# Weighted sum of the index heads: from diagonal fp32 matmuls on TensorE to multiplies and adds on GpSimd

## The chip, the core and the metric

One core of a Trainium2 chip. The metric is the device time of the whole program in microseconds, as the median of the runs; lower is better. Engines are named as the profile names them: PE (TensorE matmul), PEld (its weight load), DVE (VectorE), ACT (ScalarE), POOL (GpSimd), SP (SyncE, which issues the DMAs). SBUF is the on-chip memory, PSUM the banks that PE writes.

## The reference

One inference step of a one-layer encoder on 2048 prompt positions and 64 sample positions. The part that matters here is the sparse attention. For each query an index score is computed for every key from eight small heads, the best k keys are kept, and attention runs over those:

```
s = einsum('bthd,bsd->bths', qi, ki)                 # 8 index heads, 32 dims each
score = einsum('bth,bths->bts', wi, relu(s))         # weighted sum over the 8 heads
score = where(visible, score, -inf)
top_val, top_idx = top_k(score, top_k)               # 256 kept (144 in the sample block)
... softmax attention over the chosen keys, 8 heads in 2 groups ...
```

Around it stand an input projection, a pooling mixer, cross-attention into 256 memory tokens (4 heads), an output projection, and a gated feed-forward with a short causal convolution. All data are fp32.

## The kernel before

The program runs as phases with a barrier between them: memory keys, projection, attention (`phase_attend`), and twice mix and feed-forward. The change touches `phase_attend` alone, which stands from about 572 to 1778 us of the trace.

**Blocks and heads.** `phase_attend` walks 17 blocks of queries: 0 to 15 are prompt blocks of 128 rows, block n with 128(n+1) keys; block 16 is the sample block, 64 rows and 576 keys. The keys of a block are cut in equal segments of at most 512 columns: one segment for blocks 0 to 3, two for 4 to 7, three for 8 to 11, four for 12 to 15, two for 16; 42 segments and 17,984 columns in all. A block has nine heads: 0 to 7 over its own keys, 8 (L907, L908) over the memory tokens. The order of each engine's queue is written out by hand, one head after the other (`slots()`).

**Three blocks at once.** While block n's heads run, the index scores of block n+2 are computed and the key choice ("pick") of block n+1 is made. Per head of block n the queues hold, in this order:

- PE: logits of the next head, two matmuls (L920, L921) per segment into two PSUM banks `ps_l`, with up to two index pieces behind each middle segment and the rest behind the last; then transposes of the probabilities (L933), one late index piece, and the value matmuls (L965). An index piece is one head of one segment: a raw matmul (L877) into one of two banks `ps_i`, and a matmul with a 128x128 diagonal of the head's weight (L892) that adds relu of the raw scores into the bank `ps_s`. Raw matmul i+1 is issued ahead of diagonal matmul i. In the trace each L892 matmul shows as two.
- ACT: relu of each piece from `ps_i` to one of three SBUF tiles `relu` (L1007), after a segment's eighth piece a copy of `ps_s` to `scores` (L1012), which signals `seg_kept`; then the copies of the transposed probabilities (L799) and the exponentials of the next head (L1020).
- DVE: the mask is added to each segment's logits and their maximum taken (L1174), one per segment, from PSUM; L1177 and L1178 make the negated maximum that the exponentials wait for; then two parts of the pick.
- POOL: eight diagonals per block (L862), for block n+2 once block n+1 has been summed.

A tenth of block n+2's index pieces stands at each of heads 0 to 7 of block n and the rest, about two tenths, at head 8 (`portion`).

**The pick** of block n+1 has 16 parts, two behind each of heads 0 to 7 of block n. Part 0 first waits for `seg_kept` of all segments of block n+1. Blocks 0 and 1 need none; the other fifteen (blocks 2 to 16) find the k-th score by eleven halvings. One halving is a counting pass over the whole row (L1073, with an accumulator read), a step on one column (L1076), and a step on one column with two tensor inputs (L1077):

```
st.step(dve.tensor_scalar(low_work, row, col(mids, r), None, ALU.is_gt, ALU.add, accum_out=col(counts, r)))
st.step(dve.tensor_scalar(col(back), col(counts, r), b.keep - 0.5, col(steps, r - 1), ALU.is_ge, ALU.mult))
st.step(dve.scalar_tensor_tensor(col(mids, r + 1), col(back), col(steps, r), col(mids, r), ALU.subtract, ALU.add))
```

Parts 12 to 15 make the mask with passes over the whole row, among them L1085, L1088, L1100, L1116 and L1117, and short steps between them. Part 15 ends with a load of a counter into registers (L1125).

**The feed-forward** is not changed. Its POOL instructions (L1482, L1483) are two-input tensor operations from SBUF to SBUF, and DVE works beside them; that is where the trace shows the two engines side by side.

## Time and profile before

| | us |
|---|---|
| median of 3 runs | 3713.04 (3710.76 to 3717.03) |
| span of the profiled execution | 3702.1 |
| PE busy, whole span | 3263.2 |
| DVE busy, whole span | 2260.1 |
| ACT busy, whole span | 1078.5 |
| POOL busy, whole span | 785.9 |

The page gives the profiled execution its span alone, from the first to the last instruction; the median lies 10.9 us above that span, and that distance is taken as what lies around it. The page's slices are 92.6 us long each; `phase_attend` fills slices 7 to 19. Blocks are told apart in the trace by the moment at which a block's first negated maximum is ready: blocks 2 to 7 run from 669.3 to 988.4 us, blocks 8 to 13 to 1555.5, block 14 to 1652.5, block 16 ends at about 1778.

### The profile page before, as it was taken

The page shows a single profiled execution, that of the slowest core. Times are in us where ns is not written, and L with a number is a line of the kernel's source. Part 1 is how long each engine was busy: PE and PEld are TensorE (multiplying, and loading weights), DVE is VectorE, ACT ScalarE, POOL GpSimd, SP SyncE. Part 2 cuts the span into 40 slices and gives each one's busy share as a digit, 9 for nine tenths or more (in the row PEclk, how much of TensorE's full clock was granted, in tenths as well). Part 3 has the DMA queues.
Part 4 walks back from the last instruction along what each step waited for, and adds up shares of the span by engine and source line. Part 5 has one row for each costly group of instructions (what it writes and reads, how often), then busy time and mean ns, then how long its engine had stood idle before and what let it go on. Part 6 is the DMA issues. An engine that isn't in the chain of part 4 may idle for free. (4 is left out here: it accounts for less than half of the span.)

```text
span 3702.1 us, 51508 instructions
## 1 busy us (share of the span) xinstructions
PE 3263.2 (88%) x19482; PEld 2934.2 (79%) x19482; DVE 2260.1 (61%) x4788; ACT 1078.5 (29%) x1854; POOL 785.9 (21%) x404
## 2 busy tenths in 40 slices
PE   3999985787888887888789999999979899999997
PEld 2777764566666665667689999999969899999997
DVE  5667672777777766684226656656531666666654
ACT  2222222455455544444212221221221211211221
POOL 0000002111000000000245433433214434434420
PEclk7999996999999998999889999999989899999999
DMA  4122225221111010000321111111132211111101
GB/s 138 63 93 84 76 86 151 55 55 33 49 28 28 28 28 25 14 15 13 114 86 35 57 45 34 57 45 34 33 113 75 69 35 45 57 34 45 57 11 48
DMA packets 164909, 202.67 MB, mean 55 GB/s; under 512 B 27775, under 2 KB 138660, under 8 KB 162596
## 3 DMA queue, kind: packets, MB, share of 16 engines
q1 hardware_dynamic: 164772, 200.90, 17.2%
q8 instruction: 79, 1.29, 0.1%
q14 instruction: 58, 0.48, 0.0%
HBM read 155.61 MB, written 45.25 MB: 54 GB/s over the span
## 5 line engine op out<-in xcount | busy, mean ns | idle before, releaser
L1642 DVE SCALAR_TENSOR_TENSOR ffn_gv<-ffn_up,ffn_taps,ffn_gv 128x1056 f32<-128x1056 f32 (+2 forms) x264 | 418.5, 1599 | 157.0 <-ACT ffn_gv L1595 150.6
L1663 DVE TENSOR_TENSOR feed_hT<-feed_hT,ffn_ps_d 128x352 f32<-128x352 f32 x528 | 275.3, 522 | 329.1 <-PE ffn_ps_d L1548 329.1
L1535 PE MATMUL ffn_ps_u<-feed_nhi,feed_up_hi 128*128 128x352 f32 x2112 | 459.7, 326 | 15.8 <-DVE feed_nlo L1673 11.0
L1535 PE MATMUL ffn_ps_u<-feed_nhi,feed_up_lo 128*128 128x352 f32 x2112 | 456.6, 324 | 0.0
L1535 PE MATMUL ffn_ps_u<-feed_nlo,feed_up_hi 128*128 128x352 f32 x2112 | 456.2, 324 | 0.0
L1535 PEld LDWEIGHTS ffn_ps_u<-feed_nhi,feed_up_hi 128*128 128x128 f32 x2112 | 360.9, 190 | 19.3 <-DVE feed_nlo L1673 12.4
L1548 PE MATMUL ffn_ps_d<-ffn_a_hi,ffn_down_hi 128*128 128x352 f32 x1056 | 343.9, 326 | 29.3 <-DVE ffn_a_lo L1654 24.0
L1535 PEld LDWEIGHTS ffn_ps_u<-feed_nhi,feed_up_lo 128*128 128x128 f32 x2112 | 363.8, 188 | 0.0
L1535 PEld LDWEIGHTS ffn_ps_u<-feed_nlo,feed_up_hi 128*128 128x128 f32 x2112 | 360.2, 188 | 0.0
L862 POOL TENSOR_SCALAR att_diag<-ident,keep_w 128x128 f32<-128x128 f32 (+1 forms) x136 | 79.6, 606 | 1310.7 <-PE att_ps_s L892 800.6
L1548 PE MATMUL ffn_ps_d<-ffn_a_lo,ffn_down_hi 128*128 128x352 f32 x1056 | 343.0, 325 | 0.0
L1548 PE MATMUL ffn_ps_d<-ffn_a_hi,ffn_down_lo 128*128 128x352 f32 x1056 | 342.6, 324 | 0.0
L1174 DVE CUSTOM_DVE_ANT_0 att_probs<-att_ps_l,att_mask 128x512 f32<-128x512 f32 (+10 forms) x336 | 192.7, 602 | 244.0 <-PE att_ps_l L921 237.2
L892 PE MATMUL att_ps_s<-att_relu,att_diag 128*128 128x512 f32 (+12 forms) x672 | 324.3, 568 | 16.6 <-ACT att_relu L1007 16.0
L965 PEld LDWEIGHTS att_ps_o<-att_v,att_pT 128*128 128x128 f32 x2176 | 271.1, 194 | 77.9 <-ACT att_pT L799 60.9
L965 PE MATMUL att_ps_o<-att_v,att_pT 128*128 128x128 f32 x2176 | 290.1, 281 | 24.3 <-ACT att_pT L799 20.5
L1602 ACT ACTIVATE ffn_a_hi<-ffn_gv 128x1056 fp32r<-128x1056 f32 x44 | 47.9, 1088 | 841.1 <-DVE ffn_gv L1652 841.1
L1482 POOL TENSOR_TENSOR feed_up_hi<-feed_raw_up,feed_ones 128x1024 fp32r<-128x1024 f32 x82 | 173.3, 2113 | 460.6 <-PE ffn_ps_u L1535 460.6
L799 ACT ACTIVATE att_pT<-att_ps_p 128x512 f32<-128x512 f32 (+3 forms) x370 | 182.5, 527 | 237.9 <-PE att_ps_p L933 237.6
L1073 DVE TENSOR_SCALAR_CACHE_REDUCE att_work<-att_scores,att_mids 128x384 f32<-128x384 f32 (+14 forms) x165 | 236.0, 1430 | 3.2
L1007 ACT ACTIVATE att_relu<-att_ps_i 128x512 f32<-128x512 f32 (+12 forms) x336 | 173.0, 525 | 220.7 <-PE att_ps_i L877 219.5
L1548 PEld LDWEIGHTS ffn_ps_d<-ffn_a_hi,ffn_down_hi 128*128 128x128 f32 x1056 | 200.9, 190 | 30.2 <-DVE ffn_a_lo L1654 24.5
(258 smaller groups left out, 5964.5 us busy)
## 6 DMA issues: line engine op xcount, KB each, us to landing
feed_raw_up<-in_w_up SPq DMA_DIRECT2D x44, 1024.0 KB, 4.9
scratch_sT<-proj_sT SPq DMA_DIRECT2D x16, 1472.0 KB, 5.2
ffn_raw_down<-in_w_down SPq DMA_DIRECT2D x22, 1024.0 KB, 4.9
feed_nlo<-scratch_mixT SPq DMA_DIRECT2D x16, 528.0 KB, 7.7
proj_x<-in_x_prompt SPq DMA_DIRECT2D x16, 512.0 KB, 4.7
att_qi<-scratch_sT SPq DMA_DIRECT2D x16, 512.0 KB, 3.6
att_qa<-scratch_sT SPq DMA_DIRECT2D x16, 512.0 KB, 5.2
att_qb<-scratch_sT SPq DMA_DIRECT2D x32, 256.0 KB, 5.8
```

The costliest lines, as they stand in the source:

```text
L799: ins = act.activation(dst, src, ACT.Copy)
L862: ins = pool.tensor_scalar(diag[0:b.T, b.n % 2, h, 0:b.T], ident[0:b.T, 0:b.T], keep["w8"][0:b.T, b.n, h:h + 1], None, ALU.mult)
L892: ins = pe.matmul(ps_s[0:b.T, 0:hi - lo], diag[0:b.T, b.n % 2, h, 0:b.T], relu[0:b.T, count % 3, 0:hi - lo], start=(h == 0), stop=(h == IH ...
L965: ins = pe.matmul(ps_o[0:T, P * slot:P * slot + P], pT[0:hi - lo, seq % 2, k, 0:T], values, start=first, stop=last)
L1007: act.activation(relu[0:T, i % 3, 0:hi - lo], ps_i[0:T, i % 2, 0:hi - lo], ACT.Relu).then_inc(relu_ready, 1)
L1073: st.step(dve.tensor_scalar(low_work, row, col(mids, r), None, ALU.is_gt, ALU.add, accum_out=col(counts, r)))
L1174: dve.tensor_tensor_reduce(probs[0:T, seq % 2, lo:hi], ps_l[0:T, (first + s) % 2, 0:hi - lo], mask[0:T, u, lo:hi], 1.0, -3.0e38, ALU.add, ...
L1482: st.step(pool.tensor_tensor(hi, raw, ones[:, 0:1].unsqueeze(1).broadcast_to(list(raw.shape)), ALU.mult))
L1535: ins = pe.matmul(ps_u[:, half, s, 0:SUB], a[:, q, k, :], b[:, k, SUB * s:SUB * s + SUB], start=(k == 0 and n == 0), stop=(k == KC - 1 and ...
L1548: ins = pe.matmul(ps_d[:, j % 2, 0:SUB], a[:, e, P * c:P * c + P], b[:, e, SUB * s:SUB * s + SUB], start=(e == 0 and n == 0), stop=(e == 1 ...
L1642: ins = dve.scalar_tensor_tensor(gv[:, half, lo:hi], up[:, lo + shift + j - 2:hi + shift + j - 2], taps[:, 2 * j + half, e:e + 1], gv[:, h ...
L1663: dve.tensor_tensor(at, at, ps_d[:, j % 2, 0:SUB], ALU.add).then_inc(partial_read[j % 2], 1)
```

## The change

The diagonals, the matmuls with them and the bank `ps_s` are gone. ACT writes relu of four heads of a segment side by side into one of three tiles of 4 x 512 columns. POOL multiplies each tile in place by the four weights (`weigh`), adds the first tile to the second (this signals `paired`), adds the upper two heads to the lower two, and adds the last two into `scores`, which signals `seg_kept`. Raw index scores have three banks in place of two. ACT no longer copies scores; before it begins a tile it waits until POOL is done with what the tile held three groups ago. SP reloads the index queries once the raw scores have used them. The semaphore lists follow from that and are left out here.

```diff
--- before.py
+++ after.py
...
-        diag = m.sb("diag", [P, 2, IH, P])
-        relu = m.sb("relu", [P, 3, 512])
+        relu = m.sb("relu", [P, RING, 4, 512])
...
-        ps_i, ps_s, ps_l = m.ps("ps_i", [P, 2, 512]), m.ps("ps_s", [P, 512]), m.ps("ps_l", [P, 2, 512])
+        ps_i, ps_l = m.ps("ps_i", [P, 3, 512]), m.ps("ps_l", [P, 2, 512])
...
-                    sp.wait_ge(seg_summed, segs_before[n - 1])
+                    sp.wait_ge(raw_scores, IH * segs_before[n - 1])
...
         @block.gpsimd
         def _(pool):
+            st = Steps(pool, pool_steps)
+
+            def weigh(b, s, half):
+
+                w = b.segs[s][1] - b.segs[s][0]
+                group = 2 * (segs_before[b.n] + s) + half
+                at = relu[0:b.T, group % RING, :, 0:w]
+                pool.wait_ge(relu_ready, 4 * group + 4)
+                weights = keep["w8"][0:b.T, b.n, 4 * half:4 * half + 4].unsqueeze(2).broadcast_to([b.T, 4, w])
+                st.step(pool.tensor_tensor(at, at, weights, ALU.mult))
+                return at
+
             for b in BLOCKS:
-                if b.n >= 2:
-                    pool.wait_ge(seg_summed, segs_before[b.n - 1])
-                for h in range(IH):
-                    ins = pool.tensor_scalar(diag[0:b.T, b.n % 2, h, 0:b.T], ident[0:b.T, 0:b.T], keep["w8"][0:b.T, b.n, h:h + 1], None, ALU.mult)
-                ins.then_inc(diag_ready, 1)
+                for s, (lo, hi) in enumerate(b.segs):
+                    first_four, last_four = weigh(b, s, 0), weigh(b, s, 1)
+                    pool.tensor_tensor(last_four, first_four, last_four, ALU.add).then_inc(paired, 1)
+                    pool.wait_ge(paired, segs_before[b.n] + s + 1)
+                    st.step(pool.tensor_tensor(last_four[:, 0:2], last_four[:, 0:2], last_four[:, 2:4], ALU.add))
+                    if s == 0 and b.n >= 2:
+                        pool.wait_ge(scores_taken, b.n - 1)
+                    pool.tensor_tensor(scores[0:b.T, b.n % 2, lo:hi], last_four[:, 0], last_four[:, 1], ALU.add).then_inc(seg_kept, 1)
+            pool.wait_ge(seg_kept, segs_before[-1])
...
-            def raw_index(b, i):
-
-                if i == 0:
-                    pe.wait_ge(qi_loaded[b.n % 2], 16 * (b.n // 2 + 1))
-                    pe.wait_ge(diag_ready, b.n + 1)
-                lo, hi = b.segs[i // IH]
-                count = IH * segs_before[b.n] + i
-                if count >= 2:
-                    pe.wait_ge(relu_ready, count - 1)
-                keys = keep["kisT"] if b.sample else kiT
-                pe.matmul(ps_i[0:b.T, count % 2, 0:hi - lo], qi[:, b.n % 2, i % IH, 0:b.T], keys[:, lo:hi],
-                          start=True, stop=True).then_inc(raw_scores, 1)
-
             def index_pieces(b, numbers):
 
                 for i in numbers:
                     if i == 0:
-                        raw_index(b, 0)
-                    if i + 1 < IH * len(b.segs):
-                        raw_index(b, i + 1)
-                    h, count = i % IH, IH * segs_before[b.n] + i
+                        pe.wait_ge(qi_loaded[b.n % 2], 16 * (b.n // 2 + 1))
                     lo, hi = b.segs[i // IH]
-                    if h == 0:
-                        pe.wait_ge(seg_kept, segs_before[b.n] + i // IH)
-                    pe.wait_ge(relu_ready, count + 1)
-                    ins = pe.matmul(ps_s[0:b.T, 0:hi - lo], diag[0:b.T, b.n % 2, h, 0:b.T], relu[0:b.T, count % 3, 0:hi - lo],
-                                    start=(h == 0), stop=(h == IH - 1))
-                    if h == IH - 1:
-                        ins.then_inc(seg_summed, 1)
+                    count = IH * segs_before[b.n] + i
+                    if count >= 3:
+                        pe.wait_ge(relu_ready, count - 2)
+                    keys = keep["kisT"] if b.sample else kiT
+                    pe.matmul(ps_i[0:b.T, count % 3, 0:hi - lo], qi[:, b.n % 2, i % IH, 0:b.T], keys[:, lo:hi],
+                              start=True, stop=True).then_inc(raw_scores, 1)
...
                 for piece in portion(b, part):
                     i, s = IH * segs_before[b.n] + piece, piece // IH
                     lo, hi = b.segs[s]
+                    group = i // 4
                     act.wait_ge(raw_scores, i + 1)
-                    act.activation(relu[0:T, i % 3, 0:hi - lo], ps_i[0:T, i % 2, 0:hi - lo], ACT.Relu).then_inc(relu_ready, 1)
-                    if piece % IH == IH - 1:
-                        act.wait_ge(seg_summed, segs_before[b.n] + s + 1)
-                        if s == 0 and b.n >= 2:
-                            act.wait_ge(scores_taken, b.n - 1)
-                        act.activation(scores[0:T, b.n % 2, lo:hi], ps_s[0:T, 0:hi - lo], ACT.Copy).then_inc(seg_kept, 1)
+                    if i % 4 == 0 and group >= RING:
+                        before = group - RING
+                        act.wait_ge((paired, seg_kept)[before % 2], before // 2 + 1)
+                    act.activation(relu[0:T, group % RING, i % 4, 0:hi - lo], ps_i[0:T, i % 3, 0:hi - lo], ACT.Relu).then_inc(relu_ready, 1)
```

PE, one head of block 10 (three segments of 470, 470 and 468 columns, index pieces of block 12, 416 columns). Before:

```order
1802 L920 MATMUL att_ps_l<-att_kT,att_qa 128x470
1803 L921 MATMUL att_ps_l<-att_kT,att_qb 128x470
1804 L920 MATMUL att_ps_l<-att_kT,att_qa 128x470
1805 L921 MATMUL att_ps_l<-att_kT,att_qb 128x470
1806 L877 MATMUL att_ps_i<-att_kiT,att_qi 128x416
1807 L892 MATMUL att_ps_s<-att_relu,att_diag 128x416
1808 L877 MATMUL att_ps_i<-att_kiT,att_qi 128x416
1809 L892 MATMUL att_ps_s<-att_relu,att_diag 128x416
1810 L920 MATMUL att_ps_l<-att_kT,att_qa 128x468
1811 L921 MATMUL att_ps_l<-att_kT,att_qb 128x468
1812 L933 MATMUL att_ps_p<-ident,att_probs 128x128 x8
1813 L877 MATMUL att_ps_i<-att_kiT,att_qi 128x416
1814 L892 MATMUL att_ps_s<-att_relu,att_diag 128x416
```

and now, where the lines of the same source are L893 (raw index scores), L919 and L920 (logits), L932 and L964:

```order
1573 L919 MATMUL att_ps_l<-att_kT,att_qa 128x470
1574 L920 MATMUL att_ps_l<-att_kT,att_qb 128x470
1575 L919 MATMUL att_ps_l<-att_kT,att_qa 128x470
1576 L920 MATMUL att_ps_l<-att_kT,att_qb 128x470
1577 L893 MATMUL att_ps_i<-att_kiT,att_qi 128x416 x2
1578 L919 MATMUL att_ps_l<-att_kT,att_qa 128x468
1579 L920 MATMUL att_ps_l<-att_kT,att_qb 128x468
1580 L932 MATMUL att_ps_p<-ident,att_probs 128x128 x8
1581 L893 MATMUL att_ps_i<-att_kiT,att_qi 128x416
1582 L964 MATMUL att_ps_o<-att_v,att_pT 128x128 x4
1583 L932 MATMUL att_ps_p<-ident,att_probs 128x128 x3
```

The three L892 rows of the head are gone and nothing has taken their place; the raw matmuls stand where they stood, two of them next to each other.

POOL, the whole of the attention phase before (with the rows of the phases beside it):

```order
14 L856 UNCONDITIONAL_BRANCH
15 L862 ISA
16 L862 TENSOR_SCALAR att_diag<-ident,keep_w 128x128 x128
17 L862 TENSOR_SCALAR att_diag<-ident,keep_w 64x64 x8
18 L694 UNCONDITIONAL_BRANCH
```

and now a part of it, from the second segment of block 11 on:

```order
104 L867 TENSOR_TENSOR att_relu<-att_relu,keep_w 128x2048 x2
105 L873 TENSOR_TENSOR att_relu<-att_relu 128x2048
106 L875 TENSOR_TENSOR att_relu<-att_relu 128x1024
107 L878 TENSOR_TENSOR att_scores<-att_relu 128x512
108 L867 TENSOR_TENSOR att_relu<-att_relu,keep_w 128x2048 x2
109 L873 TENSOR_TENSOR att_relu<-att_relu 128x2048
110 L875 TENSOR_TENSOR att_relu<-att_relu 128x1024
111 L878 TENSOR_TENSOR att_scores<-att_relu 128x512
112 L867 TENSOR_TENSOR att_relu<-att_relu,keep_w 128x4x416 x2
```

136 instructions of 128 columns become 210, five per segment, of four, four, four, two and one times the segment's width.

## Rows read from the trace of the kernel before

**Rows 1.** The page, section 1: busy us (share of the span) xinstructions.
```profile
PE 3263.2 (88%) x19482; PEld 2934.2 (79%) x19482; DVE 2260.1 (61%) x4788; ACT 1078.5 (29%) x1854; POOL 785.9 (21%) x404
```

**Rows 2.** Stretches: length; PE, PEld, DVE, ACT, POOL busy; clock; DMA share, GB/s.
```profile
669.30:988.40 319.10, 262.21 (x1508) 203.55 (x1508) 251.52 (x794) 159.84 (x371) 28.31 (x46) 0.96 0.18 48
988.40:1555.50 567.10, 487.90 (x2737) 371.93 (x2736) 394.82 (x952) 276.80 (x526) 26.72 (x48) 0.96 0.10 27
1555.50:1652.50 97.00, 81.29 (x521) 63.68 (x520) 77.48 (x169) 42.87 (x79) 0.00 (x0) 0.93 0.08 21
```

**Rows 3.** The same stretches, line L892 alone: length; PE, PEld busy; clock; DMA.
```profile
669.30:988.40 319.10, 98.90 (x220) 40.67 (x220) 0.96 0.18 48
988.40:1555.50 567.10, 181.07 (x354) 65.11 (x353) 0.96 0.10 27
1555.50:1652.50 97.00, 13.03 (x35) 3.49 (x34) 0.93 0.08 21
```

**Rows 4.** DVE waits (us, times, longest): 602 to 1654 us; then the three stretches.
```profile
DVE att_idle L1106 <- issue: 42.2, 12, 3.8
...
DVE att_probs L1174 <- PE att_ps_l L921: 25.3, 19, 4.7
...
DVE att_probs L1174 <- PE att_ps_l L921: 130.2, 68, 9.5
...
DVE att_probs L1174 <- PE att_ps_l L921: 13.4, 13, 6.1
```

**Rows 5.** Timeline (start us, length us): DVE in a head of block 10.
```profile
1184.02 0.65 DVE L1174 CUSTOM_DVE_ANT_0 att_probs<-att_ps_l,att_mask 128x468 f32<-128x468 f32 x1 [0.80 <-PE att_ps_l L921]
```

**Rows 6.** POOL instructions of the feed-forward by line: ns min/median/max.
```profile
L1482 POOL TENSOR_TENSOR ffn_down_hi<-ffn_raw_down,feed_ones x22: 3602/3602/4616, 1965.7 to 3618.7; 128x2048 fp32r<-128x2048 f32 x22
...
L1483 POOL TENSOR_TENSOR feed_up_lo<-feed_raw_up,feed_up_hi x82: 2340/2407/3304, 1951.7 to 3574.4; 128x1024 fp32r<-128x1024 f32 x82
L1483 POOL TENSOR_TENSOR ffn_down_lo<-ffn_raw_down,ffn_down_hi x22: 4598/4610/5513, 1970.4 to 3622.4; 128x2048 fp32r<-128x2048 f32 x22
```

**Rows 7.** Timelines of POOL, then DVE, at 2240 us.
```profile
2239.64 3.60 POOL L1482 TENSOR_TENSOR ffn_down_hi<-ffn_raw_down,feed_ones 128x2048 fp32r<-128x2048 f32 x1 [18.65 <-PE ffn_ps_d L1548]
2243.32 4.61 POOL L1483 TENSOR_TENSOR ffn_down_lo<-ffn_raw_down,ffn_down_hi 128x2048 fp32r<-128x2048 f32 x1
...
2239.96 3.30 DVE L1637 COPY ffn_up<-feed_hist 128x2 f32 x1
2243.29 5.74 DVE L1642 SCALAR_TENSOR_TENSOR ffn_gv<-ffn_up,ffn_taps,ffn_gv 128x1056 f32<-128x1056 f32 x1
```

**Rows 8.** Two DVE lines of the feed-forward: ns min/median/max.
```profile
L1637 DVE COPY ffn_up<-feed_hist x132: 154/170/3325, 1945.5 to 3638.6; 128x2 f32 x120, 128x2 f32<-128x2 f32 x12
...
L1642 DVE SCALAR_TENSOR_TENSOR ffn_gv<-ffn_up,ffn_taps,ffn_gv x264: 274/1252/5744, 1952.4 to 3647.0; 128x992 f32<-128x992 f32 x88, 128x1056 f32<-128x1056 f32 x44
```

**Rows 9.** Timelines of POOL and DVE at 2009 us, then at 805 us.
```profile
2007.96 1.90 POOL L1482 TENSOR_TENSOR feed_up_hi<-feed_raw_up,feed_ones 128x1024 fp32r<-128x1024 f32 x1 [5.30 <-PE ffn_ps_u L1535]
...
2008.88 0.52 DVE L1663 TENSOR_TENSOR feed_hT<-feed_hT,ffn_ps_d 128x352 f32<-128x352 f32 x1 [0.98 <-PE ffn_ps_d L1548]
...
805.22 0.60 POOL L862 TENSOR_SCALAR att_diag<-ident,keep_w 128x128 f32<-128x128 f32 x1 [45.55 <-PE att_ps_s L892]
...
805.24 0.15 DVE L1178 TENSOR_SCALAR att_neg<-att_neg 128x1 f32<-128x1 f32 x1
```

**Rows 10.** Timelines of ACT, then DVE: last relu and pick, turnover to block 10.
```profile
1148.04 0.60 ACT L1007 ACTIVATE att_relu<-att_ps_i 128x512 f32<-128x512 f32 x1 [1.28 <-PE att_ps_i L877]
...
1159.57 1.75 DVE L1064 TENSOR_REDUCE att_low<-att_scores 128x1 f32<-128x1536 f32 x1
```

**Rows 11.** DVE by line and shape, 602 to 1654 us: count, busy us, mean ns.
```profile
L1077 DVE SCALAR_TENSOR_TENSOR att_mids<-att_back,att_steps,att_mids 128x1 f32<-128x1 f32 x140 | 30.8, 220 | 4.9
...
L1085 DVE TENSOR_SCALAR att_work<-att_scores,att_bound 128x2048 f32<-128x2048 f32 x1 | 1.3, 1287 | 0.0
```

**Rows 12.** The counting pass of the halvings, L1073: ns min/median/max.
```profile
L1073 DVE TENSOR_SCALAR_CACHE_REDUCE att_work<-att_scores,att_mids x165: 602/1412/2348, 635.7 to 1710.3; 128x384 f32<-128x384 f32 x11, 128x512 f32<-128x512 f32 x11, 128x640 f32<-128x640 f32 x11, 128x768 f32<-128x768 f32 x11
```

5 lines of the change are left out of this document (3 added, 2 removed).

## The prediction

> **What bounds the kernel now.** I read four views in this order. First the busy time by engine [rows 1]: PE is busy for 88% of the span and DVE for 61%, which reads as a kernel bound by PE. That is an average over phases. The change touches only the attention phase, so I read that phase by stretches [rows 2]. In blocks 2 to 7 PE is busy 262.2 of 319.1 us and DVE 251.5, nearly the same. In blocks 8 to 13 it is 487.9 of 567.1 against 394.8. In block 14, which has the light index work of the sample block beside it, DVE is busy 77.5 of 97.0 us.
>
> Busy time of DVE understates its load. The third view is what DVE waits for [rows 4]. In blocks 2 to 7 it waits for logits only 25.3 of 319.1 us, in blocks 8 to 13 130.2 of 567.1, in block 14 13.4 of 97.0. A part of its idle time is its own: at the end of a pick it loads a counter, and stands 42.2 us in 12 such places, about 3.5 us each. In blocks 2 to 7 busy time, waits and six such places make 251.5 + 25.3 + 21 = 298 of 319 us; the rest is gaps between short steps. So DVE sets the pace in blocks 2 to 7 and nearly does in blocks 8 to 13. Fourth, one head of block 10 [rows 5]: DVE waits once in it, 0.80 us, for the third segment's logits. All that PE can give back in the attention phase is what DVE waits for: 25.3 + 130.2 + 13.4 = 169 us in these stretches, and some 20 us before them.
>
> **What is removed from PE.** The diagonal matmuls are busy 98.9, 181.1 and 13.0 us in the three stretches [rows 3]. This is not the gain. The DVE waits it stands behind are the cap, and not all of them go: a mask instruction must free a bank of `ps_l` before the next logits can be written. Block 14 shows the rest that stays: with 13.0 us of diagonal matmuls in place of the 30 us of an average block of 8 to 13 (181.1 / 6), DVE still waits 13.4 us. I leave two thirds of that in each of the six shorter blocks, 9 us, and get 130 - 53 = 77 us back there. In blocks 2 to 7 I take two thirds of 25, 17 us. Block 14 gives 3, the start 3. Sum: **100 us gained**.
>
> The other removals are cheap. ACT loses 42 copies; it is busy 276.8 of 567.1 us [rows 2], so they are hidden, and their place on the path is taken by POOL, below. The third bank of `ps_i` lets PE run a piece further ahead; after the change PE is not the bound, so I give it nothing. SP's reload of index queries goes out earlier than before, and is needed two blocks later: nothing. At the start the 16 diagonals go and two small segments come (128 and 256 columns), both ahead of the key loads: nothing.
>
> **What POOL has to do.** 2048 columns of multiply take 3.60 us, 1024 of them 1.90 [rows 6, 9]; the subtract with two full inputs takes 4.60 for 2048 and 2.34 for 1024 [rows 6]. So a multiply costs 0.19 us and 1.67 ns a column, an add 0.1 us and 2.2 ns. A segment of 512 is two multiplies of 3.60, adds of 4.60, 2.35 and 1.22, in all 15.4 us. Over the 17,984 columns there are 8 columns of multiply and 7 of add each: 240 + 277 us, with the fixed parts 545 us, 533 without blocks 0 and 1. The longest stream, block 15's four segments, is 61.5 us beside block 13, which takes 109.5: POOL keeps up, at a share near one half. That it is hidden by time does not make it free.
>
> **What it does to DVE, the step that decides.** At 2239.96 us DVE issues a copy of two columns while a POOL instruction runs. It takes 0.17 us by the median of its line and here 3.30: it ends with the POOL instruction. The next, an operation with two SBUF inputs, meets the next POOL instruction of 4.61 us and takes 5.74, where the median of its line is 1.25 [rows 7, 8]. On the other side, L1663, which has one input from PSUM, takes 0.52 us inside a POOL instruction, and so does L1178 (one column, one tensor input), 0.15 us [rows 9]. So instructions with two SBUF inputs, and one-input ones in the form that runs at twice the rate (L1085: 1287 ns for 2048 columns, where L1073 takes up to 2348 [rows 11, 12]), wait for the end of POOL's instruction, whatever their own length.
>
> The Trainium skill says the same of a mechanism (SBUF — State Buffer, "Who interferes with whom"): the port pair is an exclusive lock held for a whole instruction, and a DVE instruction with one SBUF input outside the 2-port modes is not concerned. By that rule, which speaks against this change, L1073 stays free; no row here shows L1073 beside POOL.
>
> In one pick I count 25 such instructions: ten L1077; five long ones (L1085, L1088, L1100, L1116, L1117); ten short ones on 1 to 12 columns. The mask instructions L1174 read PSUM and are free. L1077 never met POOL before (its 140 calls take 220 ns on average [rows 11]), so its wait is estimated. If it falls at a random moment, it waits POOL's busy share times the mean rest of an instruction, the sum of squares over twice the sum. For a 512 segment that rest is 54 / 30.8 = 1.76 us, for 384 columns 1.34; over the blocks 1.53. The share is 533 us over the 1050 us from 604 to 1654 plus the some 150 us of this forecast, 0.44. So 0.67 us each. Bounds: zero (no wait) and 3.3 us (the copy at 2240 us). I take 0.67, since POOL's instructions are known in length and number. Blocks 1 to 13 carry 13 picks: 13 x 25 x 0.67 = 218 us; block 14's pick has POOL beside it for 18 of 97 us, 5 us. DVE has no slack to hide it where the picks run. **223 us lost.**
>
> **The new wait.** Part 0 of a pick waits for `seg_kept`, now signalled by POOL. Behind it in DVE's queue stand the masks of the next heads, for which PE waits in turn. Before, the last relu ended at 1148.64 us and the pick began at 1159.57, a distance of 10.9 us [rows 10]. POOL needs, from the last relu of a 512 segment, 3.60 + 4.60 + 2.35 + 1.22 and gaps of 0.1, 12.1 us, and PE's relief moves the pick some 2 us nearer: 3.2 us late. Segments are mostly narrower and the distances like this one, so I take 2.3 us for 13 turnovers: **30 us lost**. Bounds: 0 and 13 x 5. The ring of three tiles lets ACT run a segment ahead of POOL, whose share is a half: nothing.
>
> **Sum.** -100 + 223 + 30 = +153 us on the profiled 3702.1, which is 3855; the median lies 10.9 above the span, so 3713 + 153 = **3866 us**.
>
> **Rivals.**
> - *Only the long instructions wait* (the one-column steps slip through between two accesses). For it: L1178 took no harm. Against: the two-column copy did. Then 5 x 13 x 0.7 = 46 + 5 lost, 30 lost, 100 gained: -19 us, 3694. With no contention at all, 100 - 30 gives 3643. The point from which the sign turns: a mean wait of 0.2 us per instruction. These end on the other side. Chances 0.08 and 0.03.
> - *POOL meets DVE more often than at random.* At 2240 us the instruction behind the freed copy lost to POOL's next one [rows 7]. If the steps L1073 or L1076 are held too, or steps in a row each lose a whole POOL instruction, each of the 150 halving steps pays once more: 150 x 0.67 = 100 us more, 3966. Chance 0.14.
> - *The score stream is too late and POOL sets the pace.* It would need a share near 1; it is one half. It is in the upper tail.
> - *PE slows*: its granted clock was 0.96 and 0.93 [rows 2], with PE busy 86% and 84% of those stretches. With PE idle more often it could fall toward the lower level in places; PE then is not the bound, so 0 to 40 us, inside the range.
> - *The terms nearly cancel*, within 0.2% of before: 0.03.
>
> **How the numbers follow.** The forecast as summed has 0.70, with the wait per instruction between 0.45 and 0.95 us and the relief between 70 and 150 us: 3770 to 3945. The rival above has 0.14, those below 0.11, near no change 0.03, and 0.02 is left for times above all of these. The range takes in the forecast and most of the rival above, and leaves out the gains: 3750 to 3975. A change of 0.2% is about what a measurement of this kernel can tell. Slower by more: 0.86; within: 0.03; faster: 0.11.
>
> **What the changed profile would show.** Right: L1077 with a mean near 0.9 us and a maximum above 3; L1174 unchanged at 0.6; L1073 unchanged; POOL busy some 540 us more less 80 for the diagonals; DVE's waits for logits down to about 90 us; a wait of DVE for POOL's final add before L1064; blocks 2 to 7 longer by some 20% and blocks 12 and 13 hardly. Wrong: L1077 at 0.22 us throughout, or L1073 stretched, or POOL instructions in the attention phase far from 1.67 and 2.2 ns a column (the weights are broadcast along the columns, which no row shows with four heads), which scales the whole term.

## The result and the profile after

The changed kernel takes 3886.57 us (median of 4 runs, 3879.28 to 3890.3) against 3711.9 us: a ratio of 1.0465 (95% interval 1.0449 to 1.048), 175 us slower. The forecast was 3866, and 153 us slower.

The page of the changed kernel, busy time of each engine (us, share of the span, instructions), to be set beside [rows 1]:

```profile
PE 3148.8 (81%) x18810; PEld 2918.6 (75%) x18810; DVE 2433.8 (63%) x4788; ACT 1057.7 (27%) x1812; POOL 1259.8 (32%) x478
```

PE has lost 114 us of busy time. DVE has gained 174 us with the same 4788 instructions, and POOL 474. The span grew from 3702.1 to 3888.5.

The same blocks as in [rows 2], with their new borders (length; PE, PEld, DVE, ACT, POOL busy; granted clock; DMA):

```profile
687.20:1079.70 392.50, 230.60 (x1290) 200.11 (x1291) 308.35 (x794) 153.45 (x357) 178.43 (x70) 0.80 0.14 38
1079.70:1739.10 659.40, 414.05 (x2383) 357.56 (x2382) 506.28 (x952) 264.90 (x505) 313.12 (x110) 0.80 0.09 23
1739.10:1846.30 107.20, 75.85 (x485) 65.12 (x484) 80.62 (x169) 42.33 (x78) 24.94 (x11) 0.87 0.07 19
```

Blocks 2 to 7 grew by 73.4 us, 8 to 13 by 92.3, 14 by 10.2. PE's granted clock fell from 0.96 to 0.80 in the first two. Another 10.9 us of the span's growth lie ahead of the attention phase, in code that is unchanged, and are chance: the phase begins at 571.7 us in this trace of the kernel before and at 575.8 to 582.5 in all others, those of the kernel before with additions too. The 10.9 us by which the median lay above the profiled span, which the section on the time before took for what lies around the span, are mostly such chance as well: in the runs whose span is known the time lies 1.8 us above it (2.7 in one). The attention phase itself, from its first instruction to its last, grew from 1206.8 to 1386.1 us, by 179.3.

DVE's waits (us in total, times, longest): two rows from 600 to 1850 us, then the logits' row of each of the three stretches, against [rows 4]:

```profile
DVE att_probs L1172 <- PE att_ps_l L920: 161.2, 108, 7.4
...
DVE att_failed L1060 <- POOL att_scores L878: 38.7, 11, 5.8
...
DVE att_probs L1172 <- PE att_ps_l L920: 37.7, 16, 4.9
...
DVE att_probs L1172 <- PE att_ps_l L920: 85.0, 69, 7.4
...
DVE att_probs L1172 <- PE att_ps_l L920: 15.2, 14, 5.1
```

The waits for logits fell only from 168.9 to 137.9 us over blocks 2 to 14, and from 189.1 to 161.2 with the blocks ahead of them. A new wait of 38.7 us stands in 11 turnovers.

**Where DVE's time went.** By line and shape (count, busy us, mean ns; then idle time), 600 to 1850 us; and by line with ns min/median/max:

```profile
L1075 DVE SCALAR_TENSOR_TENSOR att_mids<-att_back,att_steps,att_mids 128x1 f32<-128x1 f32 x140 | 120.3, 859 | 4.9
L1172 DVE CUSTOM_DVE_ANT_0 att_probs<-att_ps_l,att_mask 128x512 f32<-128x512 f32 x52 | 34.6, 690 | 33.9 <-PE att_ps_l L920 33.2
...
L1075 DVE SCALAR_TENSOR_TENSOR att_mids<-att_back,att_steps,att_mids x150: 210/220/4612, 654.6 to 1902.2; 128x1 f32<-128x1 f32 x140, 64x1 f32<-64x1 f32 x10
...
L1071 DVE TENSOR_SCALAR_CACHE_REDUCE att_work<-att_scores,att_mids x165: 603/1412/2347, 653.7 to 1902.4; 128x384 f32<-128x384 f32 x11, 128x512 f32<-128x512 f32 x11, 128x640 f32<-128x640 f32 x11, 128x768 f32<-128x768 f32 x11
...
L1165 DVE TENSOR_SCALAR att_neg<-att_neg x17: 160/1231/3031, 636.7 to 1959.5; 128x4 f32<-128x4 f32 x16, 64x4 f32<-64x4 f32 x1
```

L1075, which stood in [rows 11] as L1077 with a mean of 220 ns, now has 859, from 210 to 4612. The counting pass L1071, L1073 in [rows 12], is unchanged within 1 ns, though 84 of its 165 calls start while a POOL instruction runs. The mask instruction on 512 columns is at 690 ns. L1165, the 128x4 negation for the memory head, reaches 3031.

The timeline of DVE, then of POOL (start us, length us), in a head of block 10 shows it happening:

```profile
1330.15 1.28 DVE L1075 SCALAR_TENSOR_TENSOR att_mids<-att_back,att_steps,att_mids 128x1 f32<-128x1 f32 x1
1331.47 1.81 DVE L1071 TENSOR_SCALAR_CACHE_REDUCE att_work<-att_scores,att_mids 128x1536 f32<-128x1536 f32 x1
...
1333.57 1.67 DVE L1075 SCALAR_TENSOR_TENSOR att_mids<-att_back,att_steps,att_mids 128x1 f32<-128x1 f32 x1
...
1339.76 0.22 DVE L1075 SCALAR_TENSOR_TENSOR att_mids<-att_back,att_steps,att_mids 128x1 f32<-128x1 f32 x1
...
1328.45 2.96 POOL L867 TENSOR_TENSOR att_relu<-att_relu,keep_w 128x1664 f32<-128x1664 f32 x1 [5.75 <-ACT att_relu L1010]
1331.49 3.73 POOL L873 TENSOR_TENSOR att_relu<-att_relu 128x1664 f32<-128x1664 f32 x1
```

L1075 at 1330.15 ends at 1331.43, within 0.03 us of the end of the POOL multiply (1328.45 + 2.96 = 1331.41). The L1071 that follows at 1331.47 runs 1.81 us inside a POOL add of 3.73 us and is not delayed: POOL has begun that add at 1331.49. The next L1075 at 1333.57 again ends with the POOL instruction, at 1335.24. The third, at 1339.76, meets no POOL instruction and takes 0.22. In the whole trace 54 stretched calls of L1075 start inside a POOL instruction, and each ends 0.01 to 0.02 us after it.

To count this I took, for each DVE instruction of the attention phase, its duration above the median of the same line and shape in the kernel before, and summed: **172 us held**, of which L1075 89.5, L1165 18.3, and the other lines of the pick 64. With that the growth of each stretch adds up, in us:

| | held | late scores | change of logit waits | sum | measured |
|---|---|---|---|---|---|
| blocks 2 to 7 | 56.4 | 4.7 | +12.4 | 73.5 | 73.4 |
| blocks 8 to 13 | 110.4 | 25.9 | -45.2 | 91.1 | 92.3 |
| block 14 | 3.0 | 5.2 | +1.8 | 10.0 | 10.2 |

### The profile page after: what moved, and what is told of

The parts are those of the page before. It is cut to its first block and busy times, and to the rows that moved or that the text cites. A ratio compares the mean times of both kernels' runs of the same rounds, so it can differ in the third digit from the quotient of the medians.

```text
span 3888.5 us, 50278 instructions
## 1 busy us (share of the span) xinstructions
PE 3148.8 (81%) x18810; PEld 2918.6 (75%) x18810; DVE 2433.8 (63%) x4788; ACT 1057.7 (27%) x1812; POOL 1259.8 (32%) x478
## 5 line engine op out<-in xcount | busy, mean ns | idle before, releaser
L867 POOL TENSOR_TENSOR att_relu<-att_relu,keep_w 128x2048 f32<-128x2048 f32 (+12 forms) x84 | 257.9, 3070 | 1227.0 <-ACT att_relu L1010 1226.7
L1533 PE MATMUL ffn_ps_u<-feed_nhi,feed_up_hi 128*128 128x352 f32 x2112 | 459.8, 326 | 15.5 <-DVE feed_nlo L1671 11.0
L964 PE MATMUL att_ps_o<-att_v,att_pT 128*128 128x128 f32 x2176 | 335.6, 308 | 138.7 <-ACT att_pT L799 109.8
L964 PEld LDWEIGHTS att_ps_o<-att_v,att_pT 128*128 128x128 f32 x2176 | 301.1, 216 | 179.5 <-ACT att_pT L799 152.7
L1533 PEld LDWEIGHTS ffn_ps_u<-feed_nhi,feed_up_hi 128*128 128x128 f32 x2112 | 361.2, 190 | 18.9 <-DVE feed_nlo L1671 12.4
L919 PE MATMUL att_ps_l<-att_kT,att_qa 128*128 128x512 f32 (+9 forms) x320 | 154.6, 483 | 250.6 <-DVE att_peaks L1172 179.9
L1172 DVE CUSTOM_DVE_ANT_0 att_probs<-att_ps_l,att_mask 128x512 f32<-128x512 f32 (+10 forms) x336 | 193.3, 602 | 209.4 <-PE att_ps_l L920 205.2
L919 PEld LDWEIGHTS att_ps_l<-att_kT,att_qa 128*128 128x128 f32 x320 | 71.6, 224 | 288.9 <-DVE att_peaks L1172 212.8
L1071 DVE TENSOR_SCALAR_CACHE_REDUCE att_work<-att_scores,att_mids 128x384 f32<-128x384 f32 (+14 forms) x165 | 236.0, 1430 | 3.2
L932 PE MATMUL att_ps_p<-ident,att_probs 128*128 128x128 f32 (+2 forms) x1264 | 220.1, 316 | 21.2 <-ACT att_probs L1018 12.0
```

The lines of the kernel that those rows point to most:

```text
L867: st.step(pool.tensor_tensor(at, at, weights, ALU.mult))
L919: pe.matmul(out, qa[:, u, h, 0:T], keys[:, h // GQ, lo:hi], start=True, stop=False)
L932: ins = pe.transpose(ps_p[0:width, e, P * i:P * i + T], src, ident[0:T, 0:T])
L964: ins = pe.matmul(ps_o[0:T, P * slot:P * slot + P], pT[0:hi - lo, seq % 2, k, 0:T], values, start=first, stop=last)
L1172: dve.tensor_tensor_reduce(probs[0:T, seq % 2, lo:hi], ps_l[0:T, (first + s) % 2, 0:hi - lo], mask[0:T, u, lo:hi], 1.0, -3.0e38, ALU.add, ...
L1533: ins = pe.matmul(ps_u[:, half, s, 0:SUB], a[:, q, k, :], b[:, k, SUB * s:SUB * s + SUB], start=(k == 0 and n == 0), stop=(k == KC - 1 and ...
```

## The experiments

Each was run beside the kernel before on the same chip (3713.6 to 3714.6 us there, against 3711.9 beside the changed kernel; differences to the changed kernel are uncertain by these 2 to 3 us). Theory A is the prediction's: DVE is held until a POOL instruction ends, in certain forms only. Experiments 1 to 5 ask whether that is the cause, 6 to 8 what the relief of PE is worth, and 9 to 11 whether a cure exists.

**1. The one-column step in another form.**

```diff
-st.step(dve.scalar_tensor_tensor(col(mids, r + 1), col(back), col(steps, r), col(mids, r), ALU.subtract, ALU.add))
+st.step(dve.tensor_scalar(col(mids, r + 1), col(back), col(steps, r), col(mids, r), ALU.subtract, ALU.add))
```

> The changed kernel with one edit: the last step of each halving on DVE (L1075 in the changed kernel, 150 instructions on one column) takes its third value as a second per-partition scalar in place of a second tensor input; the arithmetic is the same. Lock theory (a DVE instruction with two SBUF tensor inputs waits for the end of POOL's running instruction): its held time of 89.5 us goes from DVE's queue, a part of it comes back at later two-input instructions; 3800 to 3835 us against 3886.6. Rival (PE's lower granted clock and the late scores cost the time, the stretched steps fall into slack): under 15 us changes, 3870 or more. A third case, that a scalar operand waits as well: no change and the new form stretched to the same 4.6 us.

Measured: 3794.29 us, ratio 1.0219 (1.0202 to 1.0236), 92 less than the changed kernel and 6 below the expected range. The line in its trace:

```profile
L1075 DVE TENSOR_SCALAR att_mids<-att_back,att_steps,att_mids x150: 264/273/276, 650.4 to 1803.7; 128x1 f32<-128x1 f32 x140, 64x1 f32<-64x1 f32 x10
```

Its maximum is 276 ns under the same POOL stream, and 71 of the 150 calls start inside a POOL instruction: one tensor input and two pointer scalars (columns read once per partition) are never held here. 90 us of held time are left in the other lines, which had 83: little of the wait moved on to them. DVE's waits for logits fell too, from 205.2 to 183.4 us over the phase, which the expectation had not counted. The form costs 0.05 us more per call where POOL is idle, some 8 us in 150 calls.

**2. The same POOL work in shorter instructions.** The multiply and the first add are cut by columns into four pieces, the second add into two.

```diff
-                st.step(pool.tensor_tensor(at, at, weights, ALU.mult))
+                for p, q in cuts(w):
+                    st.step(pool.tensor_tensor(at[:, :, p:q], at[:, :, p:q], weights[:, :, p:q], ALU.mult))
```

> The changed kernel with each of POOL's large instructions cut by columns into four (the second add into two), the same work in 14 instructions a segment in place of 5, each waited for. Lock theory: what DVE waits is the rest of one instruction, so the mean rest falls from about 1.5 to about 0.5 us and DVE's 172 us of held time to 60 to 80, while POOL's busy time grows by some 40 us; 3775 to 3810 us. Rival (what counts is the share of time that POOL is at work, or the bandwidth it takes): no gain, 3880 to 3920 since POOL has more to do. PE-clock theory: 3870 to 3900.

Measured: 3799.98 us, 1.0236 (1.0216 to 1.0256). The step, here L1088:

```profile
L1088 DVE SCALAR_TENSOR_TENSOR att_mids<-att_back,att_steps,att_mids x150: 210/220/1270, 648.7 to 1797.7; 128x1 f32<-128x1 f32 x140, 64x1 f32<-64x1 f32 x10
```

POOL is busier (644.8 against 542.2 us from 600 to 1850) and holds DVE less, 81 in place of 172 us: POOL's busy time alone does not set the price, the length of its instructions does too. L1088 is still hit 53 times, but for 1270 ns at most and 29 us in all. The scores come later, 59.8 us of waits in place of 38.7.

**3. No multiplies.** The weights are left out of the scores; other keys are chosen, and the cost of ties changes (below).

```diff
-                st.step(pool.tensor_tensor(at, at, weights, ALU.mult))
```

> The changed kernel without POOL's two multiplies per segment: the eight heads are summed unweighted, so other keys are chosen; all else is done. POOL loses 258 of its 474 us in this phase. Lock theory: per 512-column segment the sum of squared lengths falls from 54 to 28, so held time from 172 to about 90, and the wait for the last add from 39 to about 10; 3775 to 3800 us. PE-clock theory: no gain beyond the 30 us of the earlier scores, 3855 or more. The choice of other keys can change how often the tie path is taken, by a few us.

Measured: 3710.36 us, 0.999 (0.998 to 1.0), 65 us under the expected range. Held time is 72 us and late scores 8.5, with POOL busy 308.5 us from 600 to 1850. The waits for logits are 187.1 us over the phase, 18 less than in the changed kernel, and some 24 us have another cause: the two picks that need a second pass over ties in the changed kernel (for blocks 7 and 13, made during blocks 6 and 12) no longer do. Experiment 7's partner below gives the size of that, 3714 - 3690.

**4. The kernel before with POOL's stream beside it.** The same multiplies and adds, released by the same relus, run on a tile that nobody reads. PE, ACT and the scores are as before.

```diff
+                    for half in range(2):
+                        pool.wait_ge(relu_ready, IH * (segs_before[b.n] + s) + 4 * half + 4)
+                        st.step(pool.tensor_tensor(tiles[half], tiles[half], weights, ALU.mult))
+                    st.step(pool.tensor_tensor(tiles[1], tiles[0], tiles[1], ALU.add))
```

> The kernel before, unchanged in its results, with one addition: POOL runs the changed kernel's five instructions per segment on a scratch tile, started by the same relu signals; nobody waits for them. The diagonals of a block are made one block earlier in POOL's queue so that they are not late. Lock theory: the stream alone costs most of the change's loss although it delivers nothing and PE has all its work: 3711.9 plus 100 to 170 us, 3810 to 3880, with the one-column step of L1077 stretched to a maximum above 3 us. Rival (the new chain PE, ACT, POOL, DVE and the idle PE cost the time): within 30 us of before, under 3745.

Measured: 3853.3 us, 1.0374 (1.0356 to 1.0391), 140 us more than before. 153 us were held, and the step L1077 (L1099 in this kernel) reaches 3926 ns. The stream alone, without any of the change's other parts and with all of PE's work in place, makes most of the loss.

**5. The same with the step of experiment 1.**

> The kernel before, with POOL's stream of multiplies and adds run beside it on a tile that nobody reads, and the step L1077 with pointer scalars. Against the same kernel with the two-input step (3853): theory A expects 3775 to 3800, since 64 us were held in that step; theory B, the wait moves on to the instruction behind the step, expects 3840 or more.

Measured: 3809.87 us, 1.0256 (1.0237 to 1.0274): 43 us less than experiment 4, 10 to 35 short of what A expected and far below B's 3840. Held time fell by 60 us, 153 to 93. Of the 17 us between, 8 are the slower form and the rest is waits: DVE waits 234.3 us for logits over the phase, 11 more than the 223.4 of experiment 4.

**6, 7. What PE's relief is worth.** In both, POOL works on two columns in all but the last add, so most of the weighted sum is left out. The second has a copy in place of the relu as well.

```diff
-                st.step(pool.tensor_tensor(at, at, weights, ALU.mult))
+                st.step(pool.tensor_tensor(at[:, :, 0:2], at[:, :, 0:2], weights[:, :, 0:2], ALU.mult))
...
-                    act.activation(relu[...], ps_i[...], ACT.Relu)
+                    act.activation(relu[...], ps_i[...], ACT.Copy)
```

> The changed kernel with POOL's first four instructions of each segment on 2 columns each and only the last add whole: the score is the unweighted sum of two heads, so other keys are chosen. PE is relieved of all diagonal matmuls and POOL holds almost nothing, so this measures what the relief of PE is worth by itself. Forecast's term (100 us relief): 3613 plus some 5 us held, about 3620. What the changed trace hints (DVE's waits for logits fell only from 189 to 161 us while PE's granted clock fell from 0.96 to 0.80): 3660 to 3690. Up to 25 us less in either case if no row needs the second tie pass. If held time and late scores were not the change's cost, it stays above 3800.

Measured: 3694.71 us, 0.9943 (0.9926 to 0.996). This does not give the relief as it stands. Zero scores tie, and one pick (its last slot, in block 1, lasts 66.7 us in place of 8.5) took the long path; the lines of 31 rounds in its trace, 671 to 741 us:

```profile
L1149 DVE MAX8 att_top<-att_work 128x8 f32<-128x384 f32 x31 | 17.4, 561 | 11.7 <-DVE att_work L1151 11.5 <-DVE att_work L1145 0.2
L1151 DVE MATCH_REPLACE8 att_work<-att_top,att_work 128x384 f32<-128x384 f32 x31 | 16.8, 543 | 0.0
```

That is +58 us, against -24 for the two passes that fell away. So a pair without ties was run, and its partner is the kernel before with the same copy:

> Relief of PE without POOL's cost and without ties: as the kernel in which POOL works on two columns per instruction except in the last add, but with a copy in place of the relu, so that no scores are exactly zero and no pick takes the long path for ties. The products with the weights and most sums are left out. To be set against the kernel before with the same copy in place of the relu. If the relief is 100 us as forecast, the two differ by 100 plus or minus 10; if it is what the filler matmuls bought back, some 60 to 80 us: this kernel 3600 to 3635.

> The kernel before with a copy in place of the relu of the index scores (the scores are then linear in the keys; nothing else is changed). It is the partner of the run above. Expected 3685 to 3715: as before, less up to 25 us where the tie passes of two picks fall away.

Measured: 3635.93 us (0.9784, 0.9766 to 0.9801) and 3690.22 us (0.9933, 0.9915 to 0.995). The relief is the difference, **54 us**, at 4 us held; 60 to 80 had been expected. By stretches, with the diagonals and then without (length; PE, PEld, DVE, ACT, POOL busy; clock):

```profile
675.00:989.00 314.00, 266.07 (x1508) 207.78 (x1508) 245.91 (x784) 160.60 (x373) 27.58 (x48) 0.95 0.18 49
989.00:1543.10 554.10, 486.88 (x2737) 371.76 (x2736) 386.59 (x942) 276.78 (x526) 26.70 (x48) 0.97 0.10 27
1543.10:1641.50 98.40, 82.69 (x520) 65.07 (x519) 77.35 (x168) 42.87 (x79) 0.00 (x0) 0.92 0.08 21
...
678.80:1008.30 329.50, 219.13 (x1290) 191.99 (x1291) 247.85 (x784) 152.88 (x357) 25.17 (x66) 0.85 0.17 45
1008.30:1496.70 488.40, 362.41 (x2384) 310.74 (x2383) 389.86 (x941) 263.44 (x505) 49.47 (x110) 0.92 0.12 31
1496.70:1591.30 94.60, 72.30 (x486) 61.66 (x484) 77.47 (x168) 42.31 (x77) 3.68 (x10) 0.90 0.08 22
```

Blocks 8 to 13 give 65.7 us and block 14 3.8, but blocks 2 to 7 *lose* 15.5 (314.0 to 329.5), with the clock at 0.85 in place of 0.95. DVE's waits for logits in blocks 2 to 7, with the diagonals and then without, account for 13.9 of them:

```profile
DVE att_probs L1174 <- PE att_ps_l L921: 29.5, 20, 4.4
...
DVE att_probs L1172 <- PE att_ps_l L920: 43.4, 17, 4.9
```

One place where they grow is the turnover from one block to the next. It is the same in the changed kernel, so its rows stand here. Timeline at the turnover from block 2 to block 3, kernel before, then the changed kernel:

```profile
711.60 2.02 PE L965 MATMUL att_ps_o<-keep_mv,att_pT 128*128 128x128 f32 x16 [2.25 <-DVE att_rows L1191]
...
714.24 0.69 DVE L1174 CUSTOM_DVE_ANT_0 att_probs<-att_ps_l,att_mask 128x512 f32<-128x512 f32 x1 [2.79 <-PE att_ps_l L921]
...
740.21 3.75 PE L964 MATMUL att_ps_o<-keep_mv,att_pT 128*128 128x128 f32 x16 [4.08 <-DVE att_rows L1189]
...
744.69 0.69 DVE L1172 CUSTOM_DVE_ANT_0 att_probs<-att_ps_l,att_mask 128x512 f32<-128x512 f32 x1 [4.63 <-PE att_ps_l L920]
```

and the granted clock (the figure behind the five engines' busy times) in PE's work ahead of the idle stretch, in that stretch and during these matmuls, kernel before, then after:

```profile
703.80:707.20 3.40, 3.40 (x9) 2.48 (x9) 1.92 (x6) 0.88 (x2) 0.00 (x0) 0.51 0.00 0
707.30:709.30 2.00, 2.00 (x13) 1.33 (x11) 0.00 (x0) 0.44 (x1) 0.00 (x0) 1.00 0.00 0
709.30:711.60 2.30, 0.05 (x1) 0.03 (x1) 1.58 (x7) 2.07 (x5) 2.15 (x4) 1.00 0.51 119
711.60:713.40 1.80, 1.80 (x17) 1.80 (x17) 0.00 (x0) 0.16 (x2) 1.80 (x4) 1.00 0.35 143
...
732.10:736.10 4.00, 3.94 (x14) 3.42 (x14) 2.17 (x7) 1.10 (x3) 0.00 (x0) 0.50 0.00 0
736.10:740.20 4.10, 0.03 (x1) 0.03 (x1) 1.58 (x7) 2.07 (x5) 3.38 (x2) 0.50 0.43 130
740.20:743.60 3.40, 3.39 (x16) 3.40 (x17) 0.00 (x0) 0.17 (x2) 3.32 (x2) 0.50 0.00 0
```

Before, PE stood idle 2.25 us, and the memory head's 16 value matmuls took 2.02 us at the full clock (1.00, 2.4 GHz). After, it stood idle 4.08, and they took 3.75 us at 0.50 (1.2 GHz). This idle stretch did not lower the clock; it was at 0.50 ahead of it. In both kernels PE had waited over 3 us for exponentials just before (to 703.55 and 732.16 us). In the kernel before it then worked for nearly 6 us, and the clock rose from 0.5 to 1.00 during that work; in the changed kernel, without the diagonals, it had 4 us of work and the clock stayed at 0.50. The logits behind them come late and DVE waits 4.63 us in place of 2.79. In experiment 7 the same 16 matmuls take 3.75 us too. Of the 17 such groups of 16, three take over 3 us in the kernel before and nine in the changed one. Over the whole phase the median of these matmuls is 421 ns, and was 275:

```profile
L965 PE MATMUL att_ps_o<-keep_mv,att_pT x272: 272/275/553, 630.1 to 1775.8; 128*128 128x128 f32 x128, 128*64 128x128 f32 x8
...
L964 PE MATMUL att_ps_o<-keep_mv,att_pT x272: 274/421/582, 643.1 to 1965.9; 128*128 128x128 f32 x128, 128*64 128x128 f32 x8
```

In blocks 2 to 7 of the clean pair these matmuls are busy 22.35 us in place of 15.93, which is about half of the 13.9 us by which the waits grow; where the other half arises was not traced.

**8. PE's work given back.** An fp32 matmul of the raw one's width stands ahead of each raw matmul, its result overwritten.

```diff
+                    pe.matmul(ps_i[0:b.T, count % 3, 0:hi - lo], ident[:, 0:b.T],
+                              keep["mv"][:, 0, :, :].rearrange("p a n -> p (a n)")[:, 0:hi - lo], start=True, stop=True)
```

> The changed kernel with an fp32 matmul of the diagonal matmul's size put ahead of every raw index matmul, into the same bank, which the raw matmul then overwrites; nobody reads it. PE has its old work back, so its granted clock should return to 0.93 or more. If the lower clock ate most of the relief: 3885 to 3925. If PE's work stood in the way as the forecast had it (100 us): 3950 to 3990. If the clock alone was the loss: below 3880.

Measured: 3947.73 us, 1.0632 (1.0614 to 1.0649), 61 more than the changed kernel though the clock rose (0.90 from 600 to 1850 us, from 0.78), and 2 under the range for the case that PE's work stood in the way as forecast. It is no measure of the relief alone: 16 of the 61 us are more held time (188 in place of 172) and 11 later scores (50.3 in place of 39.0). DVE's waits for logits rise by 30 us, from 205.2 to 234.9, nearly the 32 us by which the change had lowered them. With PE's work back, the median of the memory head's value matmuls is again that of the kernel before, and again three of the 17 groups take over 3 us:

```profile
L966 PE MATMUL att_ps_o<-keep_mv,att_pT x272: 274/275/552, 644.9 to 2019.4; 128*128 128x128 f32 x128, 128*64 128x128 f32 x8
```

**9, 10. The multiplies on ACT.** ACT scales each relu tile in place by the weight; POOL only adds. The second kernel has the one-column forms of experiment 1 in four places, the negation of L1165 as four one-column instructions, and short POOL adds.

```diff
+                    act.activation(at, at, ACT.Identity, scale=keep["w8"][0:T, b.n, h:h + 1]).then_inc(weighed, 1)
```

> The changed kernel with the weights applied by ACT: behind each relu, one piece later, ACT multiplies the previous piece in place by its head's weight; POOL only adds. Same result as the reference. Lock theory: as the kernel without weights (3710 us, held time 72 us, of which some 25 us came from a tie pass that the other keys did not need), plus what 336 more ACT instructions of 0.5 us cost, which lie mostly in ACT's idle time: 3720 to 3770. If ACT's queue becomes the pace (its relu and copies are waited for by PE): 3800 or more.

> The same, with two more edits: POOL's two larger adds cut in four and two by columns, and DVE's one-column steps with two tensor inputs, and the four-column negation of the memory heads, written as one-column steps with scalar operands. Lock theory: held time under 25 us, so 3660 to 3710, the first version at or under the kernel before. Rival: POOL's adds still make the scores late (8 to 40 us), or ACT sets the pace: 3720 or more.

Measured: 3855.85 us (1.038, 1.0362 to 1.0397) and 3824.0 (1.0293, 1.0276 to 1.031). Both are above the ranges of the theory and neither is a gain; the rival that ACT's queue is waited for came true. The held time did go down, to 92 and 11 us. In its place PE waits for ACT's copies of the transposed probabilities; PE's waits from 600 to 1850 us, ninth kernel:

```profile
PE att_ps_o L963 <- ACT att_pT L800: 242.1, 128, 3.7
```

In the changed kernel the same wait is 118.1 us, 1.2 at the longest. 336 more activations stand in ACT's queue, some of them ahead of these copies, and DVE waits 248.7 us for logits in turn, where it waited 161.2.

**11. Both cures at once.** POOL keeps the multiplies, in short pieces; DVE has the forms of the tenth kernel.

> The changed kernel with both cures at once: the step L1075 and three other one-column DVE steps take their second column as a pointer scalar, the memory head's 128x4 negation is four instructions of one column, and POOL's multiply and adds are cut by columns into four and two pieces. Theory A, DVE is held for as long as a POOL instruction runs, and only in the two-input and doubled-rate forms: held time falls from 172 us to 20 to 40, the wait for the last add rises from 39 to some 60, and the time is 3740 to 3775, below both cures alone (3794 and 3800). Theory B, POOL's traffic slows DVE whatever the length and form of the instructions: no lower than the better cure alone, 3785 or more. If POOL's stream cost nothing but the late scores, 3700.

Measured: 3773.06 us, 1.0154 (1.0136 to 1.0172), inside A's range and 21 under the better cure alone. 45 us stay held (20 to 40 expected): 25 in the five long passes of parts 12 to 15 and 20 in short steps on 8 to 12 columns, which kept their form. The late scores are now the larger term. DVE's wait for them, and one of the short steps, a one-input TENSOR_SCALAR on 8 columns (L1094 in the changed kernel, where its median is 219 ns):

```profile
DVE att_failed L1073 <- POOL att_scores L891: 61.5, 12, 7.8
...
L1107 DVE TENSOR_SCALAR att_chosen<-att_top,att_kth x15: 215/433/915, 671.7 to 1801.1; 128x8 f32<-128x8 f32 x14, 64x8 f32<-64x8 f32 x1
```

**All terms together.** Time = 3714 + held + late scores + 8 where the step has the slower form - 55 where the diagonals are gone - 24 where the two tie passes are gone + 58 where the long path is taken. The last two columns put in place of the 55 what each trace shows: how much DVE's waits for logits over the whole phase differ from the 237.2 us of the kernel before.

| kernel | held | late | sum with 55 | measured | logit waits | sum with them |
|---|---|---|---|---|---|---|
| changed kernel | 172 | 39 | 3870 | 3887 | -32 | 3893 |
| 1, scalar step | 90 | 40 | 3797 | 3794 | -54 | 3798 |
| 2, short pieces | 81 | 60 | 3800 | 3800 | -58 | 3797 |
| 3, no multiplies | 72 | 9 | 3716 | 3710 | -50 | 3721 |
| 4, before with stream | 153 | 0 | 3867 | 3853 | -14 | 3853 |
| 5, the same, scalar step | 93 | 0 | 3815 | 3810 | -3 | 3812 |
| 6, last add only | 4 | 0 | 3697 | 3695 | -58 | 3694 |
| 8, filler matmuls (no relief) | 188 | 50 | 3952 | 3948 | -2 | 3950 |
| 11, both cures | 45 | 62 | 3774 | 3773 | -49 | 3780 |
| 9, weights on ACT | 92 | 4 | 3755 | 3856 | +43 | 3853 |
| 10, the same with the cures | 11 | 11 | 3689 | 3824 | +67 | 3811 |

The 55, the 24 and the 58 are taken from experiments 6 to 8, so row 6 tests nothing and row 8 little. With the fixed 55 nine kernels agree within 17 us; 9 and 10 do not, by 101 and 135 us, because there the waits for logits rise instead of falling. With the measured waits all eleven agree within 13 us. That second sum is bookkeeping of DVE's own time: it shows that nothing else grew, and it does not foretell the waits. Why they fall by some 50 us or more in kernels 1, 2, 3 and 11 and by 32 only in the changed kernel stays open; the changed kernel has the lowest clock, 0.78 against 0.82 to 0.85 from 600 to 1850 us.

## Why the prediction held, step by step

- **Which engine counts: right.** PE's 114 us less of busy time brought no gain in the total, and DVE's time decided. Adding POOL's stream alone to the kernel before costs 140 us.
- **DVE held until POOL's instruction ends: right in kind, 223 forecast, 172 measured.** For L1077, now L1075, the estimate at a random moment was 0.67 us a call; measured are 859 - 220 = 639 ns. This part of the term was right by its mechanism. The other fifteen instructions of the count were priced at 13 x 15 x 0.67 = 131 us and cost some 64. The moment is not random for them: L1066, in part 0 of the pick, is hit once in 14 calls, since the pick begins when POOL has just ended its last add, and none of the 30 calls of L1079 and L1080, behind L1078, starts inside a POOL instruction. One-input steps on one column are free altogether: L1176 stays at 156 ns or less in 136 calls, 51 of which start inside one. One line was missing from the count, L1165 with 18.3 us, a one-input form on four columns outside the pick. The Trainium skill (SBUF — State Buffer, "Who interferes with whom") says that a DVE instruction with one SBUF input and outside the 2-port modes does not contend, and that two SBUF inputs do; L1071 (603/1412/2347 ns, as before) and L1075 agree.
- **Relief of PE: 100 forecast, 54 in the clean pair, 32 in the changed kernel.** The step that failed is this term: the residue of waits that I left in each block of 8 to 13 and, in blocks 2 to 7, the sign. In blocks 8 to 13 the forecast had 77 us of gain; the clean pair gives 65.7, and the changed kernel 45.2. In blocks 2 to 7 it had 17; the clean pair loses 15.5, and the changed kernel waits 12.4 more. I had named the clock as a rival but argued that PE "then is not the bound". It is, at the places where DVE waits for it: the memory head's value matmuls at a turnover run at the lower clock, and the logits stand behind them. So the waits for logits, 189 us before, went to 161 us and not to about 90.
- **Late scores: 30 forecast, 38.7 measured.** At the turnover of [rows 10], to block 10, the last relu ends at 1276.60 and the pick begins at 1288.80, 12.2 us later (12.1 forecast). ACT, POOL, then DVE's wait:

```profile
1276.00 0.60 ACT L1010 ACTIVATE att_relu<-att_ps_i 128x512 f32<-128x512 f32 x1 [1.47 <-PE att_ps_i L893]
...
1276.74 3.60 POOL L867 TENSOR_TENSOR att_relu<-att_relu,keep_w 128x2048 f32<-128x2048 f32 x1 [12.61 <-ACT att_relu L1010]
1280.42 4.53 POOL L873 TENSOR_TENSOR att_relu<-att_relu 128x2048 f32<-128x2048 f32 x1
1285.03 2.35 POOL L875 TENSOR_TENSOR att_relu<-att_relu 128x1024 f32<-128x1024 f32 x1
1287.46 1.27 POOL L878 TENSOR_TENSOR att_scores<-att_relu 128x512 f32<-128x512 f32 x1
...
1288.80 0.09 DVE L1060 MEMSET att_failed<- 128x32 f32 x1 [5.83 <-POOL att_scores L878]
```

The four POOL instructions follow one another with gaps of 0.1 us or less, and DVE is idle 5.83 us. Eleven turnovers wait 3.5 us each, where 13 had been given 2.3.
- **Sum:** -32 + 172 + 39 = +179 against -100 + 223 + 30 = +153; the attention phase grew by 179, the median by 175. The relief was forecast 68 us too large and the held time 51 us too large, and these errors work against each other. That the total missed by only 22 us is luck to that extent. Nor do the 3770 to 3945 given for the forecast come out of its two bounds: with both at their ends the same sum gives 3743 and 3989.
- **Where the time grows: wrong for the late blocks.** Blocks 2 to 7 grew by 23%, near the 20% forecast. Blocks 12 and 13 grew by 15.4 and 14.1 us, "hardly" was said. DVE is held longest of all there, 21.7 and 23.5 us against 6.0 to 18.7 in blocks 2 to 11, and the relief that was to pay for it was too small.
- **POOL's own times: right.** The forecast was 545 us for the stream; the lines, 582 to 1860 us (busy us, mean ns; idle), give 553.7. Most of the difference is POOL waiting for DVE in turn (below). The rows:

```profile
L867 POOL TENSOR_TENSOR att_relu<-att_relu,keep_w 128x2048 f32<-128x2048 f32 (+12 forms) x84 | 257.9, 3070 | 1227.0 <-ACT att_relu L1010 1226.7
L873 POOL TENSOR_TENSOR att_relu<-att_relu 128x2048 f32<-128x2048 f32 (+12 forms) x42 | 163.7, 3899 | 3.3
L875 POOL TENSOR_TENSOR att_relu<-att_relu 128x1024 f32<-128x1024 f32 (+12 forms) x42 | 85.9, 2045 | 3.3
L878 POOL TENSOR_TENSOR att_scores<-att_relu 128x512 f32<-128x512 f32 (+12 forms) x42 | 46.2, 1100 | 3.3
```

Multiplies with the weights broadcast along the columns cost as much as the feed-forward's in [rows 6].
- **The rivals.** "Only the long instructions wait" falls with L1075's maximum of 4612 ns. "More often than at random" falls too: 639 ns is near the 670 that random moments give, and the counting pass is untouched. That the loss is PE's lower clock or the new chain through POOL falls with experiment 4: it has all of PE's work, a clock of 0.90 against 0.93 from 600 to 1850 us and no wait for POOL's scores, and still loses 140 us. POOL did not set the pace at 542 busy of 1250 us.

## What to carry to other kernels

Before work moves to POOL, list DVE's instructions that read two SBUF tensors or run one input at the doubled rate, and charge each with POOL's busy share times the mean rest of a POOL instruction, however short the DVE instruction is. Here that was right for the step that comes all through the pick and twice too much for the others, whose moments are not random. A step on one column with pointer scalars escapes, and shorter POOL instructions cut the price. The gain of taking work from an engine is capped by the waits for it, and is smaller still where, as at the turnover shown, PE's clock has not come back when it starts the work that DVE waits for. By an estimate from the terms above, even a POOL stream that held nothing would leave 3714 - 55 + 39 = 3698 us, 16 us under the kernel before; no kernel tried with the full computation beats it.
